# RWKV-7 recurrence: turned diagonal blocks by way of DRAM, and a second buffer for transposed T

### Which function is being tuned?

```python
def step(state, inp):
    r_t, w_t, k_t, v_t, a_t, b_t = inp
    sa = jnp.einsum('bhvk,bhk->bhv', state, a_t)
    state = state * w_t[:, :, None, :] + sa[..., None] * b_t[:, :, None, :] + v_t[..., None] * k_t[:, :, None, :]
    return state, jnp.einsum('bhvk,bhk->bhv', state, r_t)
```

### Which lines change?

The relay writes the inverted blocks twice: once as before, and once turned (transposed) into a second DRAM tensor, `turned_inverses`, filled with zeros at the start of the stage. GpSimd therefore turns both halves of the packed inverses, and the queue does two more stores and four more loads for a chunk. The turned tiles are loaded straight into TT. The first level (4) then has no transposes and no copies of them, and its `double_q` waits for the turned tiles. TT alternates between two buffers, so that the next chunk's tiles can land while the current chunk still reads its own; GpSimd clears both at the start, and in each later chunk the quarter that the last level wrote. The space of the second buffer comes out of a filler, `over_out`.

```diff
+        TT_odd = sb("TT_odd", [P, 4, 4, P])
-        over_out = sb("over_out", [P, OUT_END_WORDS - FRONT_WORDS - behind])
+        over_out = sb("over_out", [P, OUT_END_WORDS - FRONT_WORDS - behind - 16 * P])
...
-        TURNS = 2 * PER
+        TURNS = 2 * PER - 4
...
-        NT, TT = NTx, TTx
+        NT, TT = NTx, (TTx, TT_odd)
...
+                sp.dma_start(io["turned_inverses"], io["zeros"]).then_inc(zeroed, 16)
...
-                def relay_back(c):
+                def relay_back(c, side):
                     for z, src in enumerate((solved, turned)):
                         sp.wait_ge(solved_done[z], c + 1)
                         sp.dma_start(scratch_blocks("inverses", z), half(src, z)).then_inc(solved_stored[z], 16)
+                    for z, src in enumerate((turned, solved)):
+                        sp.dma_start(scratch_blocks("turned_inverses", z), half(src, z)).then_inc(turned_stored[z], 16)
                     sp.wait_ge(cleared, c + 1)
                     for z in range(2):
                         sp.wait_ge(solved_stored[z], 16 * c + 16)
                         for q in range(TILES):
                             sp.dma_start(tile(Tm, z, q), scratch_tile("inverses", z, q)).then_inc(tiles_loaded[z], 16)
+                    for z in range(2):
+                        sp.wait_ge(turned_stored[z], 16 * c + 16)
+                        for q in range(TILES):
+                            sp.dma_start(tile(TT[side], z, q), scratch_tile("turned_inverses", z, q)).then_inc(turned_loaded[z], 16)
...
-                    gp.tensor_copy(half(turned, 1), half(solved, 1).rearrange("p i j -> p j i")).then_inc(solved_done[1], 1)
+                    gp.tensor_copy(turned[:, :, :], solved[:, :, :].rearrange("p i j -> p j i")).then_inc(solved_done[1], 1)
...
+                def clear_last_level(c, side):
+
+                    gp.wait_ge(u_done, 8 * c - 8)
+                    gp.sem_inc(waited, 1)
+                    for z in range(2):
+                        gp.memset(groups_of(TT[side], z)[HEADS[z], :, HEADS[1 - z]], 0.0).then_inc(last_cleared, 1)
+                    gp.wait_ge(last_cleared, 2 * c)
+                    gp.sem_inc(waited, 1)
...
                     if not last:
+                        if not first:
+                            clear_last_level(c + 1, 1 - side)
                         key_part(c + 1, 1 - side)
                         clear(c + 1)
                         invert(c + 1)
...
-                            for h in range(2):
+                            for h in range(2 if lv > FIRST_LEVEL else 0):
                                 act.wait_ge(tt_done, TURNS * c + turn(lv, z, h))
-                                nc.scalar.activation(TT[:, 2 * z + h], bank4(T_BANK + h), ACT.Copy).then_inc(tt_out, 1)
+                                nc.scalar.activation(TT[side][:, 2 * z + h], bank4(T_BANK + h), ACT.Copy).then_inc(tt_out, 1)
...
-                        for h in range(2):
+                        for h in range(2 if lv > FIRST_LEVEL else 0):
                             if turn(lv, z, h) > 2:
                                 pe.wait_ge(tt_out, TURNS * c + turn(lv, z, h) - 2)
...
                         pe.wait_ge(p_out, PER * c + pair(lv, z))
-                        pe.wait_ge(tt_out, TURNS * c + turn(lv, z, 1))
                         if lv == FIRST_LEVEL:
+                            pe.wait_ge(turned_loaded[z], LANDED * c + LANDED)
                             pe.wait_ge(prod_out, made + 9 + z)
+                        else:
+                            pe.wait_ge(tt_out, TURNS * c + turn(lv, z, 1))
```

More of the change, by code:

```diff
@@ L1986, in rwkv_mix @@
         tiles_loaded = [sem("tiles_loaded0"), sem("tiles_loaded1")]
+        last_cleared = sem("last_cleared")
+        turned_stored = [sem("turned_stored0"), sem("turned_stored1")]
+        turned_loaded = [sem("turned_loaded0"), sem("turned_loaded1")]
         c_ready = sem("c_ready")
@@ L2048, in turn @@
         def turn(lv, z, h):
-            return 4 * (lv - FIRST_LEVEL) + 2 * z + h + 1
+            return 4 * (lv - FIRST_LEVEL - 1) + 2 * z + h + 1
         def changed(m, z, lv):
@@ L2171, in body @@
                     relay_out(c + 1)
-                    relay_back(c + 1)
+                    relay_back(c + 1, 1 - side)
                     if further:
@@ L2188, in _ @@
                 load_front(1)
-                sp.wait_ge(zeroed, 16)
-                relay_back(0)
+                sp.wait_ge(zeroed, 32)
+                relay_back(0, 0)
                 load_tail(1, 1)
@@ L2219, in invert @@
                             gp.wait_ge(solved_stored[z], 16 * c)
+                            gp.wait_ge(turned_stored[z], 16 * c)
                     gp.sem_inc(waited, 1)
@@ L2258, in key_part @@
                                             ALU.mult).then_inc(c_ready, 1)
+                def clear_last_level(c, side):
[5 more added lines that the diff above has]
+                    gp.sem_inc(waited, 1)
+                gp.wait_ge(proj.x_stored, 16)
+                gp.memset(TT[0][:, :, :, :], 0.0).then_inc(last_cleared, 1)
+                gp.wait_ge(last_cleared, 1)
                 invert(0)
@@ L2262, in _ @@
                 clear(0)
+                proj.wait_stored(gp, len(proj.outs))
+                gp.wait_ge(cleared, 1)
+                gp.memset(TT[1][:, :, :, :], 0.0).then_inc(last_cleared, 1)
+                gp.wait_ge(last_cleared, 2)
                 def body(c, side, first, last):
                     if not last:
+                        if not first:
+                            clear_last_level(c + 1, 1 - side)
                         key_part(c + 1, 1 - side)
@@ L2426, in level @@
                             else:
-                                nc.vector.tensor_copy(groups_of(TT, z)[HEADS[z], :, HEADS[1 - z]], bank8(Q_BANK + z)[HEADS[z]]
+                                nc.vector.tensor_copy(groups_of(TT[side], z)[HEADS[z], :, HEADS[1 - z]], bank8(Q_BANK + z)[HEADS[z]]
                                                       ).then_inc(inv_out, 1)
@@ L2666, in double_q @@
                         pe.wait_ge(p_out, PER * c + pair(lv, z))
-                        pe.wait_ge(tt_out, TURNS * c + turn(lv, z, 1))
                         if lv == FIRST_LEVEL:
+                            pe.wait_ge(turned_loaded[z], LANDED * c + LANDED)
                             pe.wait_ge(prod_out, made + 9 + z)
-                        t_of = lambda u: TT[:, 2 * z + u // 4, u % 4, :]
+                        else:
+                            pe.wait_ge(tt_out, TURNS * c + turn(lv, z, 1))
+                        t_of = lambda u: TT[side][:, 2 * z + u // 4, u % 4, :]
                         p_of = lambda u: Pb[:, z, u, :]
@@ L2739, in body @@
                                 cols = COLS_OF[h]
-                                last = nc.tensor.matmul(K.ps[2 + z][:, cols], TT[:, 2 * z + h, blk[z], :],
+                                last = nc.tensor.matmul(K.ps[2 + z][:, cols], TT[side][:, 2 * z + h, blk[z], :],
                                                         rhs[:, z, cols], start=True, stop=True)
@@ L2786, in build @@
         io["x_parked"] = nc.dram_tensor("x_parked", (P, DC, T), F32, kind="Internal").ap()
-        for name in ("blocks", "inverses"):
+        for name in ("blocks", "inverses", "turned_inverses"):
             io[name] = nc.dram_tensor(name, (16 * MATRIX_WORDS,), F32, kind="Internal").ap()
```

### Where does the old version spend its time?

The page is one execution under the profiler, slowest core; times in us unless marked ns, Lnnn a source line. Parts: engine busy times, 40 slices in busy tenths (PEclk is TensorE's granted clock), DMA queues, the critical chain, the costliest instruction groups (busy, mean ns, idle before and its releaser), DMA issues. The chain is left out here.

```text
span 4316.4 us, 60163 instructions
## 1 busy us (share of the span) xinstructions
PE 4186.4 (97%) x22308; PEld 3398.4 (79%) x22308; DVE 2369.0 (55%) x4017; ACT 1442.1 (33%) x1974; POOL 448.4 (10%) x386
## 2 busy tenths in 40 slices
PE   6989999999999999998989999899999999999999
PEld 2456888888888888885789998788888888888887
DVE  6775894555235555556366664687555423444444
ACT  2252333333222222224434443333333323222222
POOL 0001340000000000000432221334000000000000
PEclk9999999999999999998999999999999999999999
DMA  6401245665646666654522221234566665565554
GB/s 269 142 21 69 89 146 177 208 206 196 209 168 236 221 237 218 239 194 149 193 72 59 60 48 42 109 108 146 183 208 208 208 193 176 181 202 181 201 184 141
DMA packets 320459, 700.98 MB, mean 162 GB/s; under 512 B 80120, under 2 KB 146168, under 8 KB 312352
## 3 DMA queue, kind: packets, MB, share of 16 engines
q1 hardware_dynamic: 318000, 682.14, 46.8%
q0 software_dynamic: 2304, 16.78, 1.1%
HBM read 538.39 MB, written 161.00 MB: 162 GB/s over the span
## 5 line engine op out<-in xcount | busy, mean ns | idle before, releaser
L1426 DVE TENSOR_TENSOR pe_lo<-pe_raw,pe_hi 128x2048 fp32r<-128x2048 f32 x222 | 508.9, 2293 | 1270.3 <-ACT pe_hi L1192 1270.3
L860 PE MATMUL bank<-pe_hh,pe_hi 128*128 128x512 f32 x2304 | 913.4, 396 | 13.4 <-DVE pe_hl L1340 9.3
L862 PE MATMUL bank<-pe_hh,pe_lo 128*128 128x512 f32 x2304 | 899.6, 390 | 0.0
L861 PE MATMUL bank<-pe_hl,pe_hi 128*128 128x512 f32 x2304 | 899.3, 390 | 0.0
L860 PE MATMUL bank<-pe_ah,pe_hi 128*128 128x512 f32 x2048 | 796.7, 389 | 0.0
L861 PE MATMUL bank<-pe_al,pe_hi 128*128 128x512 f32 x2048 | 796.7, 389 | 0.0
L862 PE MATMUL bank<-pe_ah,pe_lo 128*128 128x512 f32 x2048 | 796.7, 389 | 0.0
L1192 ACT ACTIVATE pe_hi<-pe_raw 128x2048 fp32r<-128x2048 f32 x272 | 520.3, 1913 | 580.2 <-PE bank L862 579.6
L860 PEld LDWEIGHTS bank<-pe_hh,pe_hi 128*128 128x128 f32 x2304 | 433.8, 188 | 101.5 <-DVE pe_hl L1340 10.9
L862 PEld LDWEIGHTS bank<-pe_hh,pe_lo 128*128 128x128 f32 x2304 | 433.5, 188 | 91.4
L861 PEld LDWEIGHTS bank<-pe_hl,pe_hi 128*128 128x128 f32 x2304 | 434.2, 188 | 85.7
(11 more groups left out here) (319 smaller groups left out, 4914.0 us busy)
## 6 DMA issues: line engine op xcount, KB each, us to landing
pe_raw<-in_stream SPq DMA_DIRECT2D x272, 1024.0 KB, 5.6
acts<-h SPq DMA_DIRECT2D x128, 512.0 KB, 7.3
gates<-pe_shared SPq DMA_DIRECT2D x32, 2048.0 KB, 7.4
pe_w<-gates SPq DMA_DIRECT2D x32, 2048.0 KB, 10.2
h<-acts SPq DMA_DIRECT2D x128, 512.0 KB, 4.1
ada_ring<-in_ada_w SPq DMA_DIRECT2D x32, 768.0 KB, 6.5
at_ada_ring<-in_ada_w POOLq DMA_DIRECT2D x16, 1024.0 KB, 6.9
rwkv_proj<-rp_out SPq DMA_DIRECT2D x64, 256.0 KB, 2.2
```

The costliest lines, as they stand in the source:

```text
L860: nc.tensor.matmul(out, left[0], right[0], start=start, stop=False)
L861: nc.tensor.matmul(out, left[0], right[1], start=False, stop=False)
L862: return nc.tensor.matmul(out, left[1], right[0], start=False, stop=stop)
L1426: nc.vector.tensor_tensor(lo[:, side], raw[:, side], hi[:, side].bitcast(F32), ALU.subtract).then_inc(low, 1)
```

### What were the times without the change?

| engine | busy us | share of the span |
|---|---|---|
| TensorE (PE) | 4186.4 | 97% |
| VectorE (DVE) | 2369.0 | 55% |
| ScalarE (ACT) | 1442.1 | 33% |
| GpSimd (POOL) | 448.4 | 10% |

### What was predicted before the run?

The bound was a cycle from first level through the chunk's work to the next NT, then the relay back; eight chunks at 1.75 or 0.9 us, less 0.4 each, gave about 10 us saved: 4301 us, range 4293 to 4310.

### What happened to the run time?

Slower: a run takes 0.57% more time than it did.

The changed kernel took a median of 4339.39 us over 20 runs (4316.66 to 4355.43), the kernel before 4311.09 us over 20 (4307.07 to 4320.78). The ratio is 1.0057, 95% interval [1.0047, 1.0067]: about 25 us slower. Its runs also spread almost three times as wide. The profiled execution took 4345.17 us.

What follows compares the result with a forecast made beforehand.

Steps and rivals of the forecast that it cites:

- 1.75 or 0.9 us saved a chunk: First level, transposes and copies removed: about 1.75 us saved where T is late, about 0.9 us where it isn't.
- have nothing else to wait for: First level: the first Q products (with TT) wait only for the turned blocks, so both transpose groups stand in their way.
- its 10 us: Total gain over the recurrence stage: eight chunks at 1.75 or, in some, 0.9 us, less 0.4 us each.
- less 0.4 us in each of the eight: Relay: 0.4 us a chunk deducted from the saving; T's delay was estimated at 0.3 to 0.5 us.
- delay T by 0.3 to 0.5 us a chunk: Relay over DRAM: sharing the DMA engines may make T land 0.3 to 0.5 us later, an estimate.
- the 3 us forecast: Relay's cost over the stage, deducted from the saving as 0.4 us in each of eight chunks.
- The picture of the queue: Relay: two added stores, 0.59 us each to issue, just fit the queue's 1.18 us idle before T's first load.
- The strongest way to slower: Relay: T loads queue behind both stores, turned loads land at 5.0 us; 3 us lost a chunk against 1.75; slower 0.07.
- the nine waits and 24.3 us: Recurrence stage: the trace was read as nine TensorE waits for the load of T, 24.3 us in all.

### Why was the prediction wrong?

**The cause.** Taking the first level's transposes away took away what had brought TensorE's clock back. In the kernel before, the clock fell from 2.4 to 1.2 GHz in the first level of three of the eight chunks, behind waits of 1.0 to 7.4 us, and was back before the first products with TT. In the changed kernel it fell in seven, and in four of these it stayed down through the rest of the level: these chunks needed 27.1 to 27.7 us from there to the next chunk's NT products and not 20.9 us, 26 us together where the span grew by 27 us. Leaving the transposes and their copies out of the kernel before, with nothing else changed but the operand of the products behind them, made it slower by about as much, 0.62% [0.39, 0.86], where the change cost 0.57% [0.47, 0.67]. Putting the transposes back into the changed kernel, with nobody reading them, brought it to 1.0005 [0.9996, 1.0014] of the kernel before.

**The step that failed.** The prediction took the 8 transposes of each direction off the path and counted 1.75 or 0.9 us saved a chunk, since the products behind them "have nothing else to wait for". It let the matmuls that remained keep their durations. That was the error: a group of 16 products took 3.5 us in the bad stretches and not 1.9 us. The trace of before had the warning: in three of the eight chunks the clock had fallen to half between the first products with T and the first with TT.

**The size of the saving was right at an equal clock, the total partly by luck.** With unread filler matmuls in the waits, and nothing else added to the change, the stretch from the first products with T to the first with TT took 4.5 us in the even chunks (counted from 0) against 6.2 us before, at full clock in both, and 6.1 against 7.0 us in the odd ones: 1.7 and 0.9 us. That kernel took 4302.5 us, 0.9971 [0.9959, 0.9983] of the kernel before, about where the prediction had put the change alone (4301 us). But filler in the even chunks was worth some 3 to 4 us in the kernel before by itself (0.9991 [0.9982, 1.0000]), so 8 to 9 us of the 12 us are left for the change. The prediction's own terms add up to that and not to its 10 us: T was late in five chunks, so five times 1.75 us and three times 0.9 us, less 0.4 us in each of the eight, is about 8 us.

**The cost of the relay was small, and is not known better.** The prediction let the two extra stores and four loads delay T by 0.3 to 0.5 us a chunk, an estimate that no run shows by itself. With the whole relay added and its tiles unread the kernel took 1.0005 [0.9996, 1.0014] of before, which fits the 3 us forecast and also none. The picture of the queue was wrong: the two stores were to take 0.59 us each and so just fit into its idle time, but they took up to 1.77 and 1.80 us to issue, and in chunks 2, 4 and 6 the first load of T began 4.1 to 4.6 us after the first store and not 2.5 us. In chunk 2 the products with T began 1.4 us later for it. In chunks 4 and 6 the stretch from the NT products to the first store happened to be 1.9 to 2.0 us shorter than in the profile before, which hid it; there GpSimd had waited 2.1 us for its second load of blocks, and waited 0.2 to 0.4 us at the same place after.

**The strongest way to slower was the wrong one.** It was that T and the turned tiles land late, for 4321 us. It started from a misread row: the nine waits and 24.3 us count TensorE's waits at its matmuls and again at its weight loads. At the matmuls they are five, with 15.5 us. They rose to 19.5 us, and the products with TT never waited for the turned tiles in the profiled run. A late landing of the turned tiles could be made, by issuing their stores later in the kernel with filler; it then cost more than its 1.1 to 1.8 us of waiting, since the clock fell there too (4334 us).

The Trainium skill, on the page "TensorE: Matmul & The Clock Gate", section "HAM oscillation — how this bites in real kernels", says that waits for DMA between short bursts of matmuls send the clock down, so that each burst begins cold. The trace agrees as to the fall, though not for each burst: behind a wait of 3.37 us for T a group of 16 took 3.68 us, behind 2.43 us in the kernel before it took 2.00 us. The same page, section "What's actually happening", has the clock come back once the engine is kept busy. Here that was not enough each time: with half of the first products with T done twice, TensorE was busy for all of a stretch of 39 us, mostly on 128x64 products, and at half clock for over half of it. The measurement decides.

**Open.** What about the transposes restores the clock, their shape or that they are transposes, was not separated. Nor is it known why, without them, the clock came back before the products with TT in three chunks of the changed kernel and stayed down in four. In the place of the waits, 128x512 filler did better than 128x64 filler of the same length (0.9971 against 1.0016 of the kernel before), but the one bad chunk in the latter's profile had a real wait of 2.0 us.

### What carries over to other kernels?

Before taking work off TensorE, look at the granted clock around it: if the engine waits next to it (here 1.0 to 2.6 us) and the clock already dips there, the work may be what brings it back, and its removal can cost more than it lasted. Read matmul durations of the same shape before and after; equal waits and longer groups mean the clock. Unread matmuls in a wait that exists anyway can be the cheapest cure, as long as they end before the wait does: here 1.98 us of them in the waits for T of the even chunks, with 0.4 to 0.7 us of waiting left behind them in chunks 2, 4 and 6, and 1.08 us in the waits for VectorE of the odd ones turned a loss of about 25 us into a gain of about 12 us.

### What did the runs show of the hardware that was not expected?

- Waits as short as 1.0 to 1.4 us were followed by a fall of the clock to half: behind 1.02 us in one chunk of the kernel before, behind 1.28 and 1.39 us in two of the changed kernel and behind 1.18 us in one of the kernel with the turned stores moved back, but not behind 1.41 us in another chunk of the changed kernel, nor behind 2.43 us in one of the kernel before. That the same wait sometimes does and sometimes doesn't fits the spread of the changed kernel, 4316.7 to 4355.4 us over 20 runs against 4307.1 to 4320.8.
- Once down, it stayed down through 13 to 14 us and more of the levels with TensorE busy all the time (27.4 us at a mean of 0.75). In all four long stretches of the changed kernel it was back right behind the first transposes of the next level, in the chunk shown above 18.8 us after the first product with T; with part of the first products done twice it was back only behind the second group, in both long stretches.
- A store of 1,024 rows of 64 bytes took 0.59 us to issue in most cases, but one of a chunk's stores often took 1.4 to 1.8 us: the fourth of four with 1.80 us in one chunk, the third with 1.77 us in another, and in the kernel before the second of two with 1.78 us.
